# Compressed attention jobs packed by four heads, index scores placed inside projection units, selection by the lowest scores, and gating placed ahead of masks

**Profile.** How to read it: one execution, slowest core, us unless ns; L and a number is a source line. 1 busy time by engine, 2 the same in 40 slices (tenths; PEclk the granted TensorE clock), 3 DMA queues, 4 the chain that set the end, 5 groups by cost and what they waited for, 6 DMA issues and landing times.

```text
span 1554.3 us, 24339 instructions
## 1 busy us (share of the span) xinstructions
PE 1499.2 (96%) x8516; PEld 1208.8 (78%) x8516; DVE 952.0 (61%) x2033; ACT 550.9 (35%) x1280; POOL 971.3 (62%) x1496
## 2 busy tenths in 40 slices
PE   7999999999999999999999999999998999999999
PEld 7776547678778778877989888889996877777777
DVE  6874781567676640046777788944448789894251
ACT  4446682333333310044564333341125523333100
POOL 6533415656565688776886644546888774455685
PEclk9999999999999999999999999999999999999999
DMA  7210001222222332332222211112222221121223
GB/s 257 66 48 28 28 1 46 77 71 93 93 94 94 94 104 88 96 98 77 89 69 82 69 55 55 55 55 76 95 82 70 87 88 49 48 68 55 68 95 108
DMA packets 37774, 119.42 MB, mean 77 GB/s; under 512 B 5424, under 2 KB 7600, under 8 KB 37424
## 3 DMA queue, kind: packets, MB, share of 16 engines
q1 hardware_dynamic: 36544, 116.06, 23.3%
q10 hardware_dynamic: 1136, 2.09, 0.4%
HBM read 116.02 MB, written 2.10 MB: 76 GB/s over the span
## 4 chain that ended last, share of the span: by engine, by line
PE 79%; DVE 11%; ACT 3%; POOL 3%; issue 3%; DMA 1%; SPq 0%; POOLq 0%; ACTq 0%; DVEq 0%
PE ps L778 62%; PE ps L1240 3%; PE ps L797 2%; PE ps L791 2%; PE ps L980 2%; PE ps L902 2%; POOL wlo L645 2%; PE ps L1315 1%; DVE score L2385 1%; POOL whi L641 1%; DVE score L2384 1%; PE ps L1310 1%; ACT pts L1539 1%; DVE probs L2403 1%; PE ps L1290 1%
## 5 line engine op out<-in xcount | busy, mean ns | idle before, releaser
L778 PE MATMUL ps<-hh,whi 128*128 128x512 f32 (+1 forms) x1448 | 511.4, 353 | 5.3 <-DVE hl L2177 1.7
L778 PE MATMUL ps<-hl,whi 128*128 128x512 f32 (+1 forms) x1448 | 502.8, 347 | 0.0
L778 PE MATMUL ps<-hh,wlo 128*128 128x512 f32 (+1 forms) x1448 | 501.5, 346 | 0.0
L641 POOL TENSOR_SCALAR whi<-raw 128x256 fp32r<-128x256 f32 x564 | 257.8, 485 | 332.9 <-PE ps L778 331.4
L645 POOL TENSOR_TENSOR wlo<-raw,whi 128x256 fp32r<-128x256 f32 x564 | 442.7, 816 | 11.8
L778 PEld LDWEIGHTS ps<-hh,whi 128*128 128x128 f32 x1448 | 273.9, 189 | 59.4 <-issue 11.3
L778 PEld LDWEIGHTS ps<-hh,wlo 128*128 128x128 f32 x1448 | 274.1, 189 | 34.9
L778 PEld LDWEIGHTS ps<-hl,whi 128*128 128x128 f32 x1448 | 274.0, 189 | 33.0 <-issue 0.7
L735 POOL TENSOR_TENSOR wlo<-raw,whi 128x256 fp32r<-128x256 f32 x160 | 134.7, 873 | 92.8 <-ACT whi L1586 92.8
L1959 DVE TENSOR_TENSOR tmp<-tmp 128x512 f32<-128x512 f32 x12 | 10.8, 900 | 118.3 <-ACT tmp L1624 90.0
L778 PE MATMUL ps<-plain_high,whi 128*128 128x264 f32 (+2 forms) x232 | 74.0, 319 | 6.6 <-POOL wlo L645 6.2
(11 more groups left out here) (363 smaller groups left out, 2709.9 us busy)
## 6 DMA issues: line engine op xcount, KB each, us to landing
raw<-in_w SPq DMA_DIRECT2D x197, 512.0 KB, 3.5
raw<-in_w SPq DMA_DIRECT2D x8, 256.0 KB, 3.4
x<-in_x SPq DMA_DIRECT2D x4, 512.0 KB, 8.1
out<-x SPq DMA_DIRECT2D x8, 256.0 KB, 4.4
raw<-in_w SPq DMA_DIRECT2D x12, 128.0 KB, 2.9
raw<-in_w SPq DMA_DIRECT2D x4, 384.0 KB, 3.4
cw_k<-in_cw1k SPq DMA_DIRECT2D x1, 1024.0 KB, 5.5
cw_v<-in_cw1v SPq DMA_DIRECT2D x1, 1024.0 KB, 7.4
```

What stands on the lines that cost most here:

```text
L641: ins = pool.tensor_scalar(whi[s][:, c:c + PIECE], raw[s][:, c:c + PIECE], 1.0, 0.0, ALU.mult, ALU.add)
L778: mm = pe.matmul(out, lhs, rhs, start=start and n == 0, stop=stop and n == 2)
```

**Timings so far.**

| what | value |
|---|---|
| time, median of 3 runs | 1556.57 us (1555.93 to 1558.6) |
| the profiled execution's own time | 1556.19 us |
| its span | 1554.3 us |
| its mean granted TensorE clock | 0.994 |
| TensorE matmul busy | 1499.2 us (96%) |
| VectorE busy | 952.0 us (61%) |
| GpSimd busy | 971.3 us (62%) |
| ScalarE busy | 550.9 us (35%) |

**Reference program.**

```python
def nsa_attention(...):                      # the block: 8 heads, 2 key groups, R = 4
    ...
        s_c = jnp.einsum('bcgrd,bngd->bgrcn', qc, k_cmp).astype(jnp.float32) * scale
        s_c = jnp.where(valid_c, s_c - slopes_g[:, :, None, None] * dist_c, NEG_INF)
        p_c = jax.nn.softmax(s_c, axis=-1) * valid_c
        o_c = jnp.einsum('bgrcn,bngd->bcgrd', p_c.astype(v_cmp.dtype), v_cmp)
    ...
        o = gc[..., 0:1] * o_c + gc[..., 1:2] * o_s + gc[..., 2:3] * o_w

def indexer_sparse_attention(q, k, v, q_idx, k_idx, w_idx, k_top):    # each layer
    ...
        s = jnp.einsum('bqhd,bkd->bqhk', qib.astype(jnp.float32), k_idx_f)
        score = jnp.einsum('bqhk,bqh->bqk', jax.nn.relu(s), wib.astype(jnp.float32) * idx_scale)
        visible = key_chunk[None, :] <= qcb[:, None]
        score = jnp.where(visible[None], score, NEG_INF_2)
        _, sel = lax.top_k(score, k_top)
    ...
    return ...

def hybrid_layer(...):
    ...
    y_a = jnp.einsum('bte,ed->btd', attn * jax.nn.silu(gate_a), w_a)
    pooled = multiscale_pool(u_b, pool_w, pool_b, pool_s)
    y_b = jnp.einsum('bte,ed->btd', pooled * jax.nn.silu(gate_b), w_b)
    g_a, g_b = jnp.split(jax.nn.sigmoid(merge), 2, axis=-1)
    return x + jnp.einsum('btd,de->bte', g_a * y_a + g_b * y_b, w_out)
```

**Modification.** Four things change. A compressed job keeps its four heads in one 128x128 tile (32 columns a head, of which the last is set to zero), which is transposed at once; the compressed values are held four times over, block by block on the diagonal, so that two matmuls over 128 rows give all four heads. The selection for query tile 1, which sees 144 keys, takes the 16 lowest out in one round, on a negated and reversed copy, in place of eight rounds for the 128 highest. The index scores of a slot are issued between the chunks of that slot's last unit, in place of after its transposes; two units change slots for it. VectorE gates the finished slot ahead of the masks of the slot two later.

```diff
@@ -185,7 +185,6 @@
...
         kcmp = sb("kcmp", [P, GROUPS, NCMP], F32, both)
-        vcmp = sb("vcmp", [NCMP, GROUPS, HD], F32, both)
         plain = ExitStack()
@@ -251,6 +250,7 @@
...
         top8 = score[:, 1, 376:384]
+        lowest = score[:, 1, 0:META + P]
         first_value = score[0:2 * META, 1, 384:384 + P]
@@ -319,12 +319,17 @@
...
         SHORT = GROUPS * QT
+        vcmp = cw1["v"][:].rearrange("p c m -> p (c m)")[:, 0:GROUPS * REP * HD].rearrange("p (g m) -> p g m", g=GROUPS)
...
                 return probs[:, n // 2 % 2, :, 2 * P * (n % 2):2 * P * (n % 2 + 1)]
-            return (third, fourth, probs[:, 0], probs[:, 1])[n % 4]
+            home = (third, fourth, probs[:, 0], probs[:, 1])[n % 4]
+            if jobs1[n][0] == "cmp":
+
+                return home[:, 0, 0:P].rearrange("p (r k) -> p r k", r=REP)
+            return home
@@ -418,7 +423,8 @@
...
         def side_steps(j):
-            steps = [("select", (j, n)) for n in range(TOPK // 16)] + [("keep", j)]
+            rounds = 1 if j == 1 else TOPK // 16
+            steps = [("select", (j, n)) for n in range(rounds)] + [("keep", j)]
             return [("index", (j, hp)) for hp in range(HEADS // 2)] + steps
@@ -444,7 +450,7 @@
...
                 lead = lead_act = lead_dve = rest + named("ga0 ga1 ga2") + score_first + named("ga3") + [("weighted", 0)]
-                units = ["mg0 mg1", "gb0", "ub0 mg2", "mg3", "gb1 mg4", "ub1", "mg5", "gb2 mg6", "ub2", "mg7", "gb3 mg8",
+                units = ["mg0 mg1", "gb0", "ub0 mg2", "mg3", "gb1 mg4", "ub1", "mg5", "gb2 mg6", "ub2", "mg7 mg8", "gb3",
                          "ub3", "mg9", "mg10", "mg11", "mg12", "mg13", "mg14", "mg15", ""]
@@ -455,7 +461,7 @@
...
                 lead_dve = rest + ga[0:2] + score_first + two[0:1] + ga[2:3] + [("weighted", 0)] + ga[3:] + two[1:] + picks
-                units = ["gb0", "ub0", "mg4", "gb1", "ub1", "mg5", "mg6 gb2", "ub2", "mg7", "mg8 gb3", "ub3", "mg9",
+                units = ["gb0", "ub0", "mg4", "gb1", "ub1", "mg5 mg6", "gb2", "ub2", "mg7", "mg8 gb3", "ub3", "mg9",
                          "mg10", "mg11 mg12", "mg13", "mg14 mg15"]
@@ -930,9 +936,10 @@
...
                     pe.wait_ge(*at("hidden", "v"))
-                    for g in range(GROUPS):
-                        mm = pe.matmul(out[0:NCMP, g * HD:(g + 1) * HD], hid["v"][:, 3, g * NCMP:(g + 1) * NCMP],
-                                       cw2["v"][:, 0:HD], start=True, stop=True)
+                    for h in range(REP):
+                        for g in range(GROUPS):
+                            mm = pe.matmul(out[32 * h:32 * h + NCMP, g * HD:(g + 1) * HD],
+                                           hid["v"][:, 3, g * NCMP:(g + 1) * NCMP], cw2["v"][:, 0:HD], start=True, stop=True)
                     mm.then_inc(*tick("vcmp_made", 0))
@@ -951,6 +958,9 @@
...
                 pe.wait_ge(*at("turned_out", turn - 2) if turn >= 2 else at("normed", ("pre", DC - 1)))
+                if kind == "cmp":
+                    pe.transpose(bank[:, 0:P], probs1(n).rearrange("p r k -> p (r k)"), ident).then_inc(*tick("turned", turn))
+                    return
                 for r in range(REP):
@@ -971,10 +981,13 @@
...
                     pe.wait_ge(*at("vcmp", 0))
-                    vals = vcmp[:, g, :]
-                else:
-                    v0 = ("slc", "win", "swa").index(kind) * P + g * HD
-                    vals = v1[:, k0 // P, v0:v0 + HD]
+                    for c in range(2):
+                        mm = pe.matmul(X[:, 1, c * P:(c + 1) * P], vcmp[:, g, c * P:(c + 1) * P], pts[:, turn % 2, 0:P],
+                                       start=c == 0, stop=False)
+                    mm.then_inc(*tick("weighed", turn))
+                    return
+                v0 = ("slc", "win", "swa").index(kind) * P + g * HD
+                vals = v1[:, k0 // P, v0:v0 + HD]
                 for half in range(2):
@@ -1129,13 +1142,19 @@
...
-                def lunit(m, out, free=(None, None), half=None):
-
+                def lunit(m, out, free=(None, None), half=None, between=()):
+
+                    if between:
+                        index(*between[0])
                     high, low = weights_of(m)
-                    for tok, (lo, n) in enumerate(cols2(l) if half is None or half[1] != "ub" else [(0, TH), (TH, TH)]):
+                    spans = cols2(l) if half is None or half[1] != "ub" else [(0, TH), (TH, TH)]
+                    stops = {i * len(spans) * DC // len(between): between[i] for i in range(1, len(between))}
+                    for tok, (lo, n) in enumerate(spans):
                         if free[tok]:
...
                         for k in range(DC):
+                            if tok * DC + k in stops:
+                                index(*stops[tok * DC + k])
                             mm = three(out[:, tok, 0:n], high[:, k], low[:, k], hh[:, k, lo:lo + n],
@@ -1210,7 +1229,7 @@
...
-                def fill(f):
+                def fill(f, between=()):
                     nonlocal g_free
@@ -1227,7 +1246,7 @@
...
                         else:
-                            lunit(unit_of(kind, c), G[:, mine[0]:mine[-1] + 1], [g_free[b] for b in mine], (l, kind, c))
+                            lunit(unit_of(kind, c), G[:, mine[0]:mine[-1] + 1], [g_free[b] for b in mine], (l, kind, c), between)
                         for tok, b in enumerate(mine):
@@ -1337,6 +1356,8 @@
...
                     spacers = list(plan["units"][s])
+                    indices = [what for kind, what in plan["side"][s] if kind == "index"]
+                    woven = spacers.pop() if indices else None
                     turn0 = last_turn[s - 1] + 1 if s else 0
@@ -1344,11 +1365,10 @@
...
                             fill(spacers.pop(0))
-                    for kind, what in plan["side"][s]:
-                        if kind == "index":
-                            index(*what)
                     for f in spacers:
                         fill(f)
+                    if woven:
+                        fill(woven, indices)
                     if s in plan["mixed"]:
@@ -1503,8 +1523,12 @@
...
                     act.wait_ge(*at("vcmp_made", 0))
-                    act.copy(vcmp[:, :, :], G[0:NCMP, 0, 0:2 * HD].rearrange("p (g n) -> p g n", g=2))\
-                        .then_inc(*tick("vcmp", 0))
+                    act.wait_ge(*at("vcmp_clear", 0))
+                    for h in range(REP):
+                        rows = slice(32 * h, 32 * h + NCMP)
+                        ins = act.copy(vcmp[rows, :, h * HD:(h + 1) * HD],
+                                       G[rows, 0, 0:2 * HD].rearrange("p (g n) -> p g n", g=2))
+                    ins.then_inc(*tick("vcmp", 0))
                 elif not by_dve(f):
@@ -1536,7 +1560,9 @@
...
                 bank = X[:, 0, :] if turn % 2 == 0 else G[:, 1, :]
-                act.copy(pts[0:kn, turn % 2, :], bank[0:kn, :]).then_inc(*tick("turned_out", turn))
+                wide_ = P if kind == "cmp" else REP * P
+                act.copy(pts[0:P if kind == "cmp" else kn, turn % 2, 0:wide_],
+                         bank[0:P if kind == "cmp" else kn, 0:wide_]).then_inc(*tick("turned_out", turn))
@@ -1891,11 +1919,12 @@
...
                         exped2(s + 2)
-                    for kind, what in plan["side"][s]:
-                        if kind == "index":
-                            index(*what)
                     for f in spacers:
                         fill(f)
+                    for what in indices:
+                        index(*what)
+                    if woven:
+                        fill(woven)
                 a_high(plan["slots"] - 2)
@@ -2069,6 +2098,8 @@
...
                     dve.tensor_tensor(a[:, 3], a[:, 1], a[:, 0], ALU.mult).then_inc(*tick("hidden", n))
+                    if n == "v":
+                        dve.memset(vcmp, 0.0).then_inc(*tick("vcmp_clear", 0))
                 elif f == 7:
@@ -2085,6 +2116,8 @@
...
                     dve.wait_ge(*at("turned", last_turn1[last_user1(n)]))
+                if kind == "cmp":
+                    dve.memset(probs1(n)[:, :, NCMP:32], 0.0)
                 for r in range(REP):
@@ -2380,6 +2413,10 @@
...
                             chain(dve.tensor_tensor(sc[:, n - HD:n], sc[:, n - HD:n], vis, ALU.add))
+                        if j == 1:
+
+                            chain(dve.tensor_scalar(lowest, sc[:, ::-1], -1.0, None, ALU.mult))
+                            sc = lowest
                         for _ in range(2):
@@ -2388,7 +2425,10 @@
...
                         kp = keep[:, j % 2, 0:n]
-                        chain(dve.tensor_scalar(kp, score[:, 0, 0:n], -2e38, -BIG, ALU.is_gt, ALU.mult))
+                        if j == 1:
+                            chain(dve.tensor_scalar(kp, lowest[:, ::-1], -2e38, -BIG, ALU.is_lt, ALU.mult))
+                        else:
```

(5 more changed lines are left out.)

**Forecast.** TensorE was taken to bound the kernel, busy 1499.2 of 1554.3 us. Terms 6 + 4 + 1.2 + 4 + 0.5 - 1.5 = 14.2 us off 1556.6 gave 1542.4, predicted as 1543 us, range 1535 to 1551.

**Effect.** About level: a run takes 0.22% less time than it did.

The changed kernel takes 1554.80 us (median of 20 runs, 1552.89 to 1558.99) where the kernel before takes 1558.27 us (median of 20, 1555.17 to 1564.03). The ratio is 0.9978, with a 95% interval of 0.9969 to 0.9987. It is faster by about 3.5 us; 14 were forecast, and the time lies outside the range of 1535 to 1551.

A forecast was written before the change was run, and what follows sets the result against it.

The forecast's parts named there:

- I count 6: First attention, packed compressed jobs: TensorE loses about 9 us of work, of which 6 us counted as time saved.
- strongest way to slower: Lighter attention, about 130 to 240 us: clock 0.50 for some 40 us, costing about 20, giving 1562; slower by over 0.2%: 0.05.
- About 4 go: Layers, index scores woven into projections: of 5.0 us waiting for ScalarE's relu, about 4 us go.
- At least 4 us should return: Half clock behind index scoring at 896 and 1288 us: without the thin stretch ahead, at least 4 us return.
- 1.2: Layers, attention output waiting 1.6 us for VectorE's gating: 1.2 us of it counted as saved.
- 0.5: Selection over 144 keys: dropping 14 of 16 pairs frees VectorE some 9 us per layer, counted as 0.5 us.
- 1.5 us back: Layers, against the gain: slots that scored the index lose a spacer, VectorE's masks start later; 1.5 us lost.

**Why the prediction was wrong.**

The forecast was 1543 us, 14 less than before, as a sum of six terms; measured were 3.5 us less. The main cause is TensorE's granted clock, together with VectorE: packing the compressed jobs saved 4.6 us of TensorE's time at full clock and lost 4.1 us to a clock that fell to half more often, and the index scores woven into projection units turned a wait for ScalarE into waits for VectorE, with no less clock lost behind them. Alone, the first gives no time and the second 3.1 us, which together are nearly all of the 3.5. Over its runs the changed kernel is 7.8 us shorter at full clock (1536.6 against 1544.4, the mean of span times granted clock) and loses 16.2 us to the clock in place of 12.8. These are estimates: a us of lost clock lengthened the span by about 0.73 us, as the runs of one kernel among themselves show.

- **"I count 6" for the packed jobs** (four heads of a compressed attention job in one 128x128 transpose). Missed: this part alone took 1559.3 us against 1558.9. The TensorE work removed was put at 9 us and was about 5.4: the transposes went from 8.4 to 2.5 us, where 1 was expected, and the value matmuls from 5.2 to 5.7, where 3 was expected. The 1 came from dividing the busy time of a dense row by its count, 4.2 us by 32; each of those records lasted 274 ns, and only as they overlap is the quotient 0.13 us. A transpose that stands alone took the whole of its 0.3 us. The value matmuls stream half the columns of data, but over 128 rows by 128 columns in place of 31 by 64, and took no less. At full clock 4.6 us of span were left, near the 6. What failed is that this was taken as time. The forecast had this very mechanism as its strongest way to slower ("its clock falls to 0.50 there for some 40 us"), as an extreme and not as a term of the sum; it came at some 8 us of half clock in the mean of the runs, for the 4.1 us lost. What shows that the thinner stream does it is the reverse experiment: with four dead 128x128 matmuls, whose output nobody reads, put into each packed job ahead of its transpose, the changed kernel took 1551.4 us, 3.4 less than without them, with 10.3 us lost to the clock in place of 16.2, though the dead matmuls keep TensorE busy for 9.0 us. The same dead matmuls in the kernel before made it slower, 1563.4 against 1556.7 us.
- **"About 4 go" for the index scores' waits.** Near in size, wrong in the way. The waits for ScalarE's relu went, all 5.0 us, and this part alone is worth 3.1 us of time (5.1 at full clock). But VectorE was close behind: with this part alone TensorE waited 8.1 us for VectorE to gate an attention output, with one wait of 3.9 us, and the waits for these engines together were 11.9 us where before they were 10.9. The gain goes with a term that the forecast didn't have: the same 160 matmuls of index scores kept TensorE busy for 26.8 us in place of 34.5, and 4.3 of these 7.7 us are at full clock in both profiles (64 matmuls, 9.3 us in place of 13.6, at 409 ns each).
- **"At least 4 us should return" from the clock.** Missed. The two stretches at half clock behind the index scores vanished, and others came behind new waits: in the profile of the change, 1008 to 1016 us at 0.50 and 0.65, around the end of 3.1 us of waiting for the mixed bank of the pooling, and the same around waits of 2.8 us (for ScalarE's merge) at 930 us and 2.5 us (for the gating) at 1372 us. The profiled executions of before and after lose the same 6.8 us to the clock between 810 us and the end. With half the rounds of selection of the last two query tiles left out, and TensorE's work untouched, these three waits were gone, no stretch below 0.99 was left in the layers of the profiled execution but its last few us, and the kernel took 1538.3 us: 10.6 us shorter at full clock and 5.4 us less lost. VectorE's selection is what holds TensorE back in the layers.
- **"1.2" for VectorE gating a finished slot ahead of the masks of a later one.** Not seen: with the masks first again the changed kernel took 1555.5 us, the same within its interval of some 2 us. The order on VectorE moves the wait between the gating (8.1 us with masks first, 4.6 with gating first) and the mixed bank (0 and 3.1).
- **"0.5" for the short selection** (one round in place of eight over 144 keys). Small, as forecast, and not to be told from nothing: what the packed and the woven part save alone, 9.7 us at full clock, is already more than the 9.1 of a kernel that has both and the short selection.
- **"1.5 us back"** for later masks and lost spacers. It was too small: TensorE's waits from 700 us on for VectorE or for ScalarE's merge went from 5.9 to 13.1 us. The forecast asked only in the first attention how busy VectorE was, and not in the layers, though its own rows there had it busy for 3.48 and 3.65 of 4 us; in one stretch of the changed kernel it was 3.9 of 4.

The Trainium skill, page "TensorE: Matmul & The Clock Gate", section "HAM oscillation — how this bites in real kernels", tells of a kernel whose waits, there for transfers, bring TensorE back to its half clock again and again. This trace agrees, with waits for VectorE: the clock stood at 1.00 while TensorE was busy for 2.07 of 4 us, and at 0.50 in the 4 us that followed.

Not every dip is explained. In the profiles of the changed kernel and of packing alone the clock also falls at 100 and 124 us, ahead of the first packed transpose at 143 us. In the profiled execution with dead matmuls it doesn't, though its code up to there is the same. These two are 5.1 of the 8.5 us that the profile of the changed kernel loses between 90 and 260 us. The changed kernel also has a dip at 786 us, at the end of a 1.8 us wait for weights from GpSimd; the kernel before has the same wait and no dip. Such dips differ between executions of one program, so part of any pair of profiles is chance. Behind 130 us, the profiles of the four kernels with packed jobs and no dead matmuls have two dips each up to 250 us; those of the other four have one, one, none and none. How the 5.9 us that the dead matmuls bring back are shared between these places was not measured, so it is shown that the denser stream brings the clock back, and not at which places. Open, too, is why the time outside the span rose from 1.9 to 2.6 us in the mean, which took some 0.8 us off the gain.

**What to carry to other kernels.**

Where TensorE bounds the kernel and its clock falls behind thin stretches, removed work may be worth its time only if the stream stays dense: list span times clock and span times (1 - clock) of several runs side by side, and try the saved work as dead matmuls, which can be faster than leaving it out. Before a wait of TensorE is taken away, look at how far behind the next engine is (here VectorE, 3.9 of 4 us busy). Otherwise the wait reappears on it, and the clock dip with it.

**What was not expected of the hardware.**

- Adding matmuls that nobody reads, which kept TensorE busy for 9.0 us, made this kernel 3.4 us faster (1551.4 against 1554.8 us); the mean granted clock of its runs was 0.992 to 0.995, against 0.986 to 0.992.
- Value matmuls over 128 rows and 128 columns with 128 columns of data kept TensorE busy for 5.7 us, those over 31 rows and 64 columns with 256 columns of data for 5.2 us, 32 records each.
- At a clock of 1.00, the same 64 index-score matmuls of 409 ns each kept TensorE busy for 13.6 us when issued in groups that waited for ScalarE's relu, and for 9.3 us when spread between projection matmuls, with no wait where 1.8 us had been: the gain was larger than the waits that it removed.
- The clock dips of one program differ from run to run: the runs of packing alone took 1552.5 to 1562.2 us, with mean clocks of 0.997 to 0.986.
